# First and last expert block of a mixture-of-experts stage in another order, and a final norm by pairs of tiles

**Trace summary.** The page is one execution under the profiler, slowest core; times in us unless marked ns, Lnnn a source line. Parts: engine busy times, 40 slices in busy tenths (PEclk is TensorE's granted clock), DMA queues, the critical chain, the costliest instruction groups (busy, mean ns, idle before and its releaser), DMA issues.

```text
span 2098.8 us, 27660 instructions
## 1 busy us (share of the span) xinstructions
PE 2003.0 (95%) x10430; PEld 1695.9 (81%) x10430; DVE 1128.0 (54%) x1377; ACT 949.8 (45%) x1325; POOL 284.5 (14%) x435
## 2 busy tenths in 40 slices
PE   7999999999999999997999899997999999999992
PEld 7988888888888888886989777885788888888871
DVE  5105642112232313123776768335988888888876
ACT  5223322213344333312344444213677777777752
POOL 0000000021323232100000000001122222222210
PEclk9999999999999999999999999998899999999997
DMA  4211224242445454226223373315899999999956
GB/s 176 96 47 61 81 81 154 98 166 96 162 143 172 146 172 146 106 95 221 82 81 122 116 285 127 141 63 209 328 374 378 391 391 388 385 386 385 373 216 245
DMA packets 131383, 413.44 MB, mean 197 GB/s; under 512 B 16655, under 2 KB 37855, under 8 KB 125404
## 3 DMA queue, kind: packets, MB, share of 16 engines
q1 hardware_dynamic: 107308, 351.90, 44.7%
q0 software_dynamic: 23984, 60.26, 8.6%
HBM read 351.05 MB, written 77.82 MB: 204 GB/s over the span
## 4 chain that ended last, share of the span: by engine, by line
PE 86%; DVE 6%; issue 3%; DMA 3%; ACT 2%; SPq 0%; POOL 0%; DVEq 0%; POOLq 0%; ACTq 0%
PE psum L606 24%; PE psum L608 24%; PE psum L607 23%; PE psum L2322 2%; PE psum L2307 2%; PE psum L2213 1%; PE psum L2191 1%; PE psum L2542 1%; PE psum L2199 1%; DVE e_l L1973 1%; PE psum L2466 1%; PE psum L2162 1%; PE psum L2563 1%; DVE x L2081 0%; DMA yg<-expert_rows 0%
## 5 line engine op out<-in xcount | busy, mean ns | idle before, releaser
L1973 DVE TENSOR_TENSOR e_l<-e_raw,e_h 128x2048 fp32r<-128x2048 f32 x190 | 424.2, 2287 | 33.8 <-ACT e_h L1280 33.7
L606 PE MATMUL psum<-hT_h,w_l 128*128 128x512 f32 x1088 | 431.9, 397 | 0.0
L608 PE MATMUL psum<-hT_h,w_h 128*128 128x512 f32 x1088 | 424.3, 390 | 0.0
L607 PE MATMUL psum<-hT_l,w_h 128*128 128x512 f32 x1088 | 423.7, 389 | 0.0
L1280 ACT CAST e_h<-e_raw 128x2048 fp32r<-128x2048 f32 x190 | 351.9, 1927 | 20.1 <-PE psum L608 11.9
L1404 DVE TENSOR_TENSOR w_l<-wraw,w_h 128x2048 fp32r<-128x2048 f32 (+1 forms) x38 | 87.0, 2290 | 287.6 <-ACT w_h L974 287.6
L608 PEld LDWEIGHTS psum<-hT_h,w_h 128*128 128x128 f32 x1088 | 204.2, 188 | 43.7
L607 PEld LDWEIGHTS psum<-hT_l,w_h 128*128 128x128 f32 x1088 | 204.7, 188 | 40.1
L606 PEld LDWEIGHTS psum<-hT_h,w_l 128*128 128x128 f32 x1088 | 204.5, 188 | 39.5
L606 PE MATMUL psum<-e_h,xT_l 128*128 128x512 f32 x512 | 204.3, 399 | 5.5 <-DVE e_l L1973 4.7
L607 PE MATMUL psum<-e_l,xT_h 128*128 128x512 f32 x512 | 201.4, 393 | 0.0
(11 more groups left out here) (388 smaller groups left out, 3374.3 us busy)
## 6 DMA issues: line engine op xcount, KB each, us to landing
e_raw<-in_w_e SPq DMA_DIRECT2D x192, 1024.0 KB, 7.3
wraw<-in_w_in_t SPq DMA_DIRECT2D x37, 1024.0 KB, 4.8
pt_scratch<-stage SPq DMA_DIRECT2D x52, 512.0 KB, 2.6
gate<-pt_scratch SPq DMA_DIRECT2D x24, 512.0 KB, 3.5
rows<-rows_scratch SPq DMA_DIRECT2D x8, 1280.0 KB, 8.7
h_scratch<-xn SPq DMA_DIRECT2D x16, 512.0 KB, 3.6
yg<-expert_rows SPq DMA_DIRECT2D x16, 512.0 KB, 10.6
c_all<-attention_scratch POOLq DMA_DIRECT2D x4, 1560.0 KB, 10.4
```

Of the source, the lines that this page charges most:

```text
L606: nc.tensor.matmul(out_ap, ll, rh, start=first, stop=False)
L607: nc.tensor.matmul(out_ap, lh, rl, start=False, stop=False)
L608: return nc.tensor.matmul(out_ap, lh, rh, start=False, stop=last)
L1973: nv.tensor_tensor(e_l[:, c], e_raw[:, c], e_h[:, c].bitcast(F32), ALU.subtract).then_inc(s_el13 if c < 4 else s_el2, 1)
```

**Starting point.**

| what | value |
|---|---|
| median of 3 runs | 2101.28 us (2095.56 to 2101.39) |
| profiled execution | 2100.86 us, span 2098.8 us |
| TensorE (PE) busy | 95% of the span |
| VectorE (DVE) busy | 54% of the span |
| ScalarE (ACT) busy | 45% of the span |
| chain that ended last | PE 86%, DVE 6%, issue 3%, DMA 3%, ACT 2% |
| low part of a weight chunk, line 1973, DVE | x190, mean 2287 ns |
| high part of a weight chunk, line 1280, ACT | x190, mean 1927 ns |
| product of the overflow table, line 2500, PE | 32 small matmuls, 3.64 us |
| read back of rows, `yg` | 16 transfers of 512 KB, median 10.6 us from issue to landing |

**Reference program.**

```python
# h = rmsnorm(x); each token: best of 4 groups, then the best 2 of its 8 experts
def expert_block(args):                       # 128 rows of one expert
    xblk, eid = args
    hid = jax.nn.silu(xblk @ w1[eid]) * (xblk @ w3[eid])
    return hid @ w2[eid]
...
y = jnp.zeros((N, D), h.dtype).at[row_tok].add(yb * row_gate[:, None].astype(yb.dtype))
...
x = x + y
return rmsnorm(x, final_norm_g)
```

**Change tried.** The first block's four low parts are made before the low parts of its rows, and the overflow places after both; only the counts are read early. The overflow table's product moves behind the first hidden transposes, and the order of the second block's low parts, hidden product and activation changes. In the last block the activation and the hidden product come before the last two weight chunks, the previous down product is cut in two around the hidden transposes, and the last hidden part has buffers of its own. At the end six tiles instead of three are summed by TensorE, and the norm's short operations run once per group of one or two tiles.

```diff
+        hT3_h = Region(nc, XB_AT)("hT3_h", [P, 4, P], F32R)
+        hT3_l = Region(nc, XB_AT + 4 * FF)("hT3_l", [P, 4, P], F32R)
...
-        FINAL, SUMMED = (1, 0, 3, 2, 5, 4, 6, 7), (0, 2, 4)
+        FINAL, SUMMED = (1, 0, 2, 3, 4, 5, 6, 7), (0, 2, 3, 4, 5, 6)
+        FINAL_GROUPS = ((0, 1), (1, 3), (3, 5), (5, 7), (7, 8))
...
# ScalarE
             rows_high(0)
-            for c in range(3):
+            high(1, 0, False)
+            silu(0)
+            for c in range(1, 3):
                 high(1, c, False)
-            silu(0)
...
-            last_high(NX - 1)
             silu(NX - 1)
+            last_high(NX - 1, 4)
+            hidden_high(NX - 1, hT3_h)
+            last_high(NX - 1, 5)
             rows_out(NX - 2, False)
-            hidden_high(NX - 1)
...
# VectorE
+            def counts_read():
+                dve.wait_ge(s_cnt, 1)
+                r.link(nv.tensor_scalar(opadf[:], ps[3][:, NT * NX:(NT + 1) * NX], 1.0, -1.0, ALU.max, ALU.add))
...
             low(0, 0)
+            counts_read()
+            for c in range(1, 4):
+                low(0, c)
             rows_low(0)
-            low(0, 1)
             overflow_places()
-            low(0, 2)
-            low(0, 3)
             overflow()
...
+            hidden(0)
+            rows_low(1)
             next_low(0)
-            hidden(0)
-            next_rows_low(0)
+            low(1, 3)
             hidden_low(0)
...
-            last_low(NX - 1)
             hidden(NX - 1)
-            hidden_low(NX - 1)
+            last_low(NX - 1, 4)
+            hidden_low(NX - 1, hT3_h, hT3_l)
+            last_low(NX - 1, 5)
...
+            def x3_scaled(i):
+                tiles = slice(*FINAL_GROUPS[i])
+                dve.wait_ge(s_rt, i + 2)
+                cd.link(nv.reciprocal(rs[:, tiles], rs[:, tiles]))
...
+                for n in range(*FINAL_GROUPS[i]):
+                    t = FINAL[n]
+                    nv.scalar_tensor_tensor(x3[:, t], x3[:, t], rs[:, n:n + 1], gfin[:], ALU.mult, ALU.mult).then_inc(s_fo, 1)
...
+            for i, (n0, n1) in enumerate(FINAL_GROUPS):
+                x3_made(n0)
+                if i:
+                    x3_mean(i - 1)
+                for n in range(n0 + 1, n1):
                     x3_made(n)
...
+                if i:
+                    x3_scaled(i - 1)
+            x3_mean(len(FINAL_GROUPS) - 1)
+            x3_scaled(len(FINAL_GROUPS) - 1)
...
# TensorE
             up(0)
-            overflow_table()
             rows_transposed(1, False)
             hidden_transposed(0)
+            overflow_table()
             up(1)
...
             up(NX - 1)
-            down(NX - 2)
+            down(NX - 2, parts=(4,))
             hidden_transposed(NX - 1)
-            down(NX - 1, at=0)
+            down(NX - 2, parts=(5,))
+            down(NX - 1, at=0, hid_h=hT3_h, hid_l=hT3_l)
...
+                if n >= 4:
+                    pe.wait_ge(s_f3, FINAL.index(SUMMED[n - 4]) + 1)
                 for r in range(2):
-                    b, cols = 2 * n + r, slice(r * HALF, (r + 1) * HALF)
+                    b, cols = 2 * (n % 4) + r, slice(r * HALF, (r + 1) * HALF)
```

More of the change, by code:

```diff
@@ L1291, in silu, with hidden_high @@
                 nc.scalar.activation(sg[:], ps[2], ACT.Silu).then_inc(s_si, 1)
-            def hidden_high(b):
+            def hidden_high(b, to=hT2_h):
                 act.wait_ge(s_th, b + 1)
-                nc.scalar.copy(hT2_h[:], banks4(6)).then_inc(s_hh2, 1)
+                nc.scalar.copy(to[:], banks4(6)).then_inc(s_hh2, 1)
             def rows_out(b, first):
@@ L1314, in _, with last_high @@
                 high(0, c, True)
[L1316 to L1320, removed]
+            def last_high(b, c):
+                act.wait_ge(s_er[c], b * 16 + 16)
+                act.wait_ge(s_e13, b * 4 + (c - 3))
+                nc.scalar.copy(e_h[:, c - 4], e_raw[:, c]).then_inc(s_eh2, 1)
             def act_block(b, first):
@@ L1356, in x3_squares @@
             def x3_squares(n):
-                t = FINAL[n]
                 act.wait_ge(s_f3, n + 1)
@@ L1360, in x3_squares, with x3_root @@
                     act.wait_ge(s_ss, n)
[L1361 to L1366, removed]
-            nc.scalar.activation(rs_t[:, 0:1], ones[:, 0:1], ACT.Sqrt).then_inc(s_rt, 1)
[L1369 to L1373, removed]
+                nc.scalar.activation(fjunk[:], x3[:, FINAL[n]], ACT.Square, accum_out=ss[:, n:n + 1]).then_inc(s_ss, 1)
+            def x3_root(i):
+                tiles = slice(*FINAL_GROUPS[i])
+                act.wait_ge(s_ms, i + 1)
+                nc.scalar.activation(rs[:, tiles], ss[:, tiles], ACT.Sqrt).then_inc(s_rt, 1)
+            nc.scalar.activation(rs_t[:, 0:1], ones[:, 0:1], ACT.Sqrt).then_inc(s_rt, 1)
+            for i, (n0, n1) in enumerate(FINAL_GROUPS):
+                x3_squares(n0)
+                if i:
+                    x3_root(i - 1)
+                for n in range(n0 + 1, n1):
+                    x3_squares(n)
+            x3_root(len(FINAL_GROUPS) - 1)
         @block.vector
@@ L1910, in overflow_places @@
                 r.link(nv.tensor_tensor(md[:], m2[:], m1[:], ALU.subtract))
-                dve.wait_ge(s_cnt, 1)
-                r.link(nv.tensor_scalar(opadf[:], ps[3][:, NT * NX:(NT + 1) * NX], 1.0, -1.0, ALU.max, ALU.add))
                 r.link(nv.tensor_copy(opad[:], opadf[:]))
@@ L1987, in hidden, with hidden_low @@
                 nv.tensor_tensor(hid[:], sg[:], ps[3], ALU.mult).then_inc(s_hd, 1)
-            def hidden_low(b):
+            def hidden_low(b, high=hT2_h, to=hT2_l):
                 dve.wait_ge(s_hh2, b + 1)
-                nv.tensor_tensor(hT2_l[:], banks4(6), hT2_h[:].bitcast(F32), ALU.subtract).then_inc(s_hl2, 1)
+                nv.tensor_tensor(to[:], banks4(6), high[:].bitcast(F32), ALU.subtract).then_inc(s_hl2, 1)
             low(0, 0)
+            counts_read()
+            for c in range(1, 4):
+                low(0, c)
             rows_low(0)
-            low(0, 1)
             overflow_places()
-            low(0, 2)
-            low(0, 3)
             overflow()
@@ L2003, in next_low, with last_low @@
                     low(b + 1, c)
[L2005 to L2008, removed]
+            def last_low(b, c):
+                dve.wait_ge(s_eh2, b * 2 + (c - 3))
+                nv.tensor_tensor(e_l[:, c - 4], e_raw[:, c], e_h[:, c - 4].bitcast(F32), ALU.subtract).then_inc(s_el2, 1)
             def next_rows_low(b):
@@ L2061, in x3_made @@
                 if t in SUMMED:
-                    dve.wait_ge(s_fp, SUMMED.index(t) + 1)
-                    nv.tensor_tensor(x3[:, t], x3[:, t], psum[:, SUMMED.index(t) * D:(SUMMED.index(t) + 1) * D], ALU.add).then_inc(s_f3, 1)
+                    k = SUMMED.index(t)
+                    dve.wait_ge(s_fp, k + 1)
+                    nv.tensor_tensor(x3[:, t], x3[:, t], psum[:, k % 4 * D:(k % 4 + 1) * D], ALU.add).then_inc(s_f3, 1)
                 else:
@@ L2067, in x3_made @@
                     nv.scalar_tensor_tensor(x3[:, t], yg[:, t, 1], gates2[:, t, 1:2], x3[:, t], ALU.mult, ALU.add).then_inc(s_f3, 1)
[L2069 to L2081, removed]
@@ L2083, in _, with x3_mean @@
-            dve.wait_ge(s_fx, 16)
-            for n in range(NT + 2):
-                if n < NT:
+            def x3_mean(i):
+                tiles = slice(*FINAL_GROUPS[i])
+                dve.wait_ge(s_ss, FINAL_GROUPS[i][1])
+                nv.tensor_scalar(ss[:, tiles], ss[:, tiles], 1.0 / D, EPS, ALU.mult, ALU.add).then_inc(s_ms, 1)
+            def x3_scaled(i):
+                tiles = slice(*FINAL_GROUPS[i])
+                dve.wait_ge(s_rt, i + 2)
+                cd.link(nv.reciprocal(rs[:, tiles], rs[:, tiles]))
+                cd.link(nv.scalar_tensor_tensor(rs_t[:, tiles], ss[:, tiles], -0.5, rs[:, tiles], ALU.mult, ALU.mult))
+                cd.link(nv.tensor_tensor(rs_t[:, tiles], rs_t[:, tiles], rs[:, tiles], ALU.mult))
+                cd.link(nv.scalar_tensor_tensor(rs[:, tiles], rs_t[:, tiles], 1.5, rs[:, tiles], ALU.add, ALU.mult))
+                for n in range(*FINAL_GROUPS[i]):
+                    t = FINAL[n]
+                    nv.scalar_tensor_tensor(x3[:, t], x3[:, t], rs[:, n:n + 1], gfin[:], ALU.mult, ALU.mult).then_inc(s_fo, 1)
@@ L2086, in _ @@
+            dve.wait_ge(s_fx, 16)
+            for i, (n0, n1) in enumerate(FINAL_GROUPS):
+                x3_made(n0)
+                if i:
+                    x3_mean(i - 1)
+                for n in range(n0 + 1, n1):
                     x3_made(n)
[L2087 to L2090, removed]
+                if i:
+                    x3_scaled(i - 1)
+            x3_mean(len(FINAL_GROUPS) - 1)
+            x3_scaled(len(FINAL_GROUPS) - 1)
@@ L2543, in rows_transposed, with down @@
                     ins.then_inc(s_tx, 1)
[L2545 to L2549, removed]
+            def down(b, at=4, parts=(4, 5), hid_h=hT2_h, hid_l=hT2_l):
+                if parts[0] == 4:
```

(6 more changed lines are left out.)

**Estimate beforehand.** TensorE was taken to set the expert stage's pace, with VectorE making it wait where the change acts and limiting the tail. Gains of about 9, 4 and 4.7 us sum to 17.7: 2101.3 - 17.7 = 2083.5 us, range 2077 to 2091.

**Effect.** The edit saved 0.51% of the run time.

The changed kernel takes 2089.33 us (median of 5 runs, 2088.38 to 2090.36) against 2101.28 us before (5 runs, 2095.56 to 2102.05). The ratio is 0.9949, with a 95% interval of 0.9935 to 0.9964. The time lies inside the forecast range of 2077 to 2091 us, near its upper end: about 12 us of the forecast 17.7 came.

The account below looks back on a forecast made before the run.

Parts of the forecast that it names:

- The first block: Start of the expert stage: three weight splits fill VectorE's idle time, 48 products run back to back; gain about 9 us.
- the limit it named: Start: VectorE must still make nine splits (20.6 us), so the second block's hidden transposes come at about 1494.
- The lead through the loop: Loop after the start: loads move earlier too, so TensorE should keep its lead; no gain of its own stated.
- the case against the change: Earlier loads delay the first row gather, DMA keeps the loop's pace: about 2102 us; within 0.3% 0.04, slower 0.02.
- The last block: End of the loop: last down product starts about 2.3 us earlier, takes 5.5 instead of 7.4 us; gain about 4 us.
- The tail: End of the kernel: more tiles summed by TensorE and fewer rounds of short operations, less waits; gain about 4.7 us.
- three more tiles summed by TensorE: Tail: a summed tile costs VectorE 1.13 us against two passes as long as the 1.28 us scaling; saves about 4 us.
- fewer short operations: Tail: three fewer rounds of short operations on VectorE save 2 to 3 us.
- the 2 us of waits: Tail: waits for gathered tiles and products take back some 2 us of the saving.
- The premise under it: Tail: VectorE is the limit there; no size of its own.

**Why the prediction held in its direction and missed in the tail.**

**The main cause.** Most of the fall from 2101.28 to 2089.33 us comes from the first block: VectorE makes three weight splits of 2.29 us in the 7.4 us in which it used to wait for the first gathered rows. TensorE's 48 products of the first block then run without the 4.7 us stall, and the granted clock over the first two blocks is higher (0.95 instead of 0.85). With this order of splits put alone into the kernel before, the time fell from 2101.64 to 2093.57 us. With the rest of the first block's new order it fell to 2091.71 us. The last block's new order gives another 3 us of the profiled time up to the last copy of rows out of PSUM, and the new tail gives nothing: with the tail left as it was, the kernel took 2086.55 us.

**The first block: right in size, and the limit it named is a narrow one.** The forecast was about 9 us: the stall goes, but nine splits in a row (20.6 us) on VectorE hold the second block's hidden product until about 1493.5, and its transposes to about 1494. They started at 1493.98, in a profile that reached the first product 1.40 us later than the one before. The stretch from the first up product to the third block's hidden transposes shrank from 63.71 to 54.04 us, by 9.67. The transposes did not wait for VectorE, though: TensorE's last down product ahead of them starts at 1493.74, and they follow it without idle time. TensorE's own work (35.87 us busy of 37) ends at nearly the same moment as VectorE's, and VectorE is the later of the two only by the 0.73 us that TensorE then waits for the next rows' low part.

**The lead through the loop: right.** It was forecast that the loop keeps the lead. Between the third block's hidden transposes and the last copy of rows out of PSUM, the kernel with the new start alone needs 526.43 us where the one before needs 527.16. The 0.73 us fall in the last block, where TensorE's wait for the last hidden product shrank from 1.9 to 1.2 us. From 1530 to 2010 us TensorE is busy for 480.00 of 480 us in both kernels, so it and not the nearly full DMA (busy share 1.00 before, 0.99 after) sets the loop's pace. The DMA took nothing back, and the case against the change (the DMA keeps the loop's old pace and the lead is lost, 2102 us) did not come.

**The last block: right in mechanism, a little under its size.** The forecast was about 4 us: a start of the last down product about 2.3 us earlier, and full clock in it. From the hidden transposes of the block before the last to the start of the last down product are 18.65 us now (2011.79 to 2030.44). Before, the same block's transposes come 17.82 us, one round of the loop, behind 2002.24, and the product starts at 2040.97: 20.91 us. The product itself, up to the copy, shrank from 7.38 to 5.93 us. Together that is 3.71 us. As 0.73 us of it came with the new start alone, the last block's own new order gives 2.98.

**The tail: wrong.** The forecast was a gain of 4.7 us, as the sum of about 4 us for three more tiles summed by TensorE and 2 to 3 us for fewer short operations, less 2 us of waits. The saving on VectorE is there: the sums, added or multiplied, fell from 16.4 to 12.5 us and the short operations from 6.3 to 4.0 us. Six more diagonal matrices cost 1.2 us, ahead of the first tile. Such operations overlap a little, and in all VectorE's busy time from the last store to the end fell from 32.52 to 28.08 us. The term that failed is the 2 us of waits. Behind VectorE's first tile the waits rose from 1.2 to 8.7 us, by 7.5: 7.2 us for TensorE's sums and 1.5 us for the norm's roots on ScalarE. The premise under it, that VectorE is the limit of the tail, failed with it, because the forecast put TensorE's own time for a summed tile at nothing. The tail grew from 50.45 to 50.83 us, so it lacks 5.1 of the 6.1 us by which the gain between the two spans (11.6 us) falls short of the forecast. With half of TensorE's products left out and all else kept, the tail was 46.26 us: 4.57 of the missing 5.1 us are TensorE's time. (The forecast's sum 2101.3 - 17.7 is 2083.6, not 2083.5, which changes nothing.)

What one tile costs TensorE can be read from the chain of the changed kernel, where its rows alternate between the two gates (two records each):

```profile
2046.53 2.04 PE psum L2616 x2
2048.57 1.71 PE psum L2617 x2
2050.28 1.71 PE psum L2616 x2
2051.99 1.10 PE psum L2617 x2
...
2061.67 0.86 PE psum L2616 x2
2062.53 0.86 PE psum L2617 x2
2063.39 0.86 PE psum L2616 x2
2064.25 0.86 PE psum L2617 x2
```

One product of 512 columns takes 0.86 us here, as two records, so a tile of four products takes 3.43 us. The first tile takes 6.56 us. TensorE comes to it after 10.26 us of idle time, and the granted clock is 0.50 from 2046 to 2052 and 1.00 from 2053 to 2070: the lower and the higher of the clock's two levels (1.2 and 2.4 GHz), with 1.71 us for a product at the one and 0.86 at the other. VectorE would need two passes of 1.28 us for the same tile. A tile arrives about every 2.6 us, by the waits of the kernel before that ended with tiles (2061.88, 2064.47, 2067.04 and 2069.59), so the six sums in a row, from 2046.53 to 2070.27, became the chain.

The trace of the kernel before held this price. The first and the last of the four products of its second summed tile, two records to a row:

```profile
2064.47 1.10 PE L2598 MATMUL psum<-yg,diag 128*128 128x512 f32 x2 [1.06 <-DMA yg<-expert_rows]
...
2067.12 1.02 PE L2599 MATMUL psum<-yg,diag 128*128 128x512 f32 x2
```

The last starts 2.65 us behind the first, so the four take about 3.5 us, more than the 2.6 us between two arrivals.

The timeline of the changed kernel has another kind of product to set beside this, from the last down product:

```profile
2031.44 0.40 PE L610 MATMUL psum<-e_l,hT_h 128*128 128x512 f32 x1
...
2031.68 0.39 PE L611 MATMUL psum<-e_h,hT_h 128*128 128x512 f32 x1
```

The expert products, whose operands are of the type fp32r, start 0.23 to 0.24 us apart at full clock for the same 512 columns. The operands of the sums are plain float32, and 0.86 / 0.23 is 3.7. The Trainium skill, page "FP8 and Floating Point Precision", section "TensorE Precision Notes", states that true FP32 takes four passes through the array. By that rule the trace agrees, a little under four at 3.7.

Summing fewer tiles is not the remedy by itself. With three summed tiles in the new order the kernel took 2088.05 us and the tail 51.21 us: VectorE's wait for TensorE fell from 7.2 to 3.6 us while its own work rose from 28.08 to 30.76 us. With the first and the last block changed and the tail left as it was, the kernel took 2086.55 us, 2.78 us less than the changed kernel; by the profiles 0.71 us of the difference lie in the tail and 1.71 ahead of the expert stage.

**What stays open.** The changed kernel's profile reached the first up product 1.40 us later than the one before, in code that is the same. The profiles of the seven kernels put that mark between 1457.17 and 1458.93. Part of it is one group of eight small matmuls at the faster or the slower clock (granted 1.00 and 0.50), first of the kernel before and then of the changed one:

```profile
1444.62 1.08 PE L2487 MATMUL psum<-r_ohb,r_ohp_last 128*128 128x32 f32 x8 [1.50 <-DVE r_ohp_last L1898]
```
```profile
1445.28 1.92 PE L2501 MATMUL psum<-r_ohb,r_ohp_last 128*128 128x32 f32 x8 [1.49 <-DVE r_ohp_last L1903]
```

The slower group is not the whole of it: with three tiles summed the same group took 1.92 us, and that kernel reached the mark at 1457.28. No run here ties the difference to the change. Six summed tiles with the norm tile by tile were not tried, so what the grouping of the norm is worth by itself is not measured.

**What to carry to other kernels.**

Look for idle time of an engine that is shortly afterwards the one others wait for, and move work there whose inputs are ready; then count what that engine must still do, because that sum and not the removed stall gives the new time. When work is moved to an engine that seems free, take the price of its own instruction in that data type and at the clock that it will have after its idle time. Here a sum that cost VectorE 2.56 us cost TensorE 3.43 us, and VectorE still 1.22 us for the add, on a path where it had to be finished in order.

**What was not expected of the hardware.**

- A product of 512 columns of plain float32 shows as two records and takes 0.86 us, against 0.23 us for one of fp32r; the first tile after 10.26 us of idle time, at a granted clock of 0.50, took 6.56 us for what later tiles do in 3.43.
- The loop's pace of 17.82 us a block did not depend on a lead of nearly 10 us, though the DMA's busy share was 1.00 before and 0.99 after from 1530 to 2010 us, where TensorE had no idle time: a round of the loop took 17.82 us before (1503.37 to 1521.19) and takes 17.82 after (1993.97 to 2011.79). With the new start and last block the time from the third block's hidden transposes to the last copy was 523.44 or 523.45 us in four profiles.
